# One decoder layer on one core: the table of token pairs per expert from 0/1 matrices, counts in six matmuls, queries rotated for all tiles at once

**Profiler page.** The page is one execution under the profiler, slowest core; times in us unless marked ns, Lnnn a source line. Parts: engine busy times, 40 slices in busy tenths (PEclk is TensorE's granted clock), DMA queues, the critical chain, the costliest instruction groups (busy, mean ns, idle before and its releaser), DMA issues. The chain is left out here.

```text
span 1331.0 us, 29451 instructions
## 1 busy us (share of the span) xinstructions
PE 1125.9 (85%) x12777; PEld 781.7 (59%) x12777; DVE 556.8 (42%) x1227; ACT 258.5 (19%) x617; POOL 256.4 (19%) x311
## 2 busy tenths in 40 slices
PE   2899997898989888889989889996199999999980
PEld 0444454666665656666665656456088888777750
DVE  1221036637475655647484653333122222222227
ACT  2120003222312122221223121322011111111112
POOL 3000010323141413223231411000411121211110
PEclk9899977796969799796969698996599999999995
DMA  9854451868494858778494858505279999999915
GB/s 333 296 219 179 135 193 35 314 237 324 166 360 179 324 188 306 281 258 334 181 352 170 341 181 286 188 0 202 68 229 346 323 330 314 337 328 323 324 59 201
DMA packets 130126, 324.19 MB, mean 244 GB/s; under 512 B 21685, under 2 KB 89093, under 8 KB 109410
## 3 DMA queue, kind: packets, MB, share of 16 engines
q0 software_dynamic: 28768, 165.20, 33.4%
q1 hardware_dynamic: 93346, 127.71, 28.7%
q10 hardware_dynamic: 7904, 29.73, 6.1%
HBM read 319.20 MB, written 19.66 MB: 255 GB/s over the span
## 5 line engine op out<-in xcount | busy, mean ns | idle before, releaser
L938 PE MATMUL ps<-region 128*32 128x128 f32 (+9 forms) x11580 | 967.0, 371 | 116.7 <-DVE region L1848 36.4
L938 PEld LDWEIGHTS ps<-region 128*32 128x32 f32 (+2 forms) x11580 | 648.4, 131 | 400.1 <-issue 284.2
L941 PE MATMUL ps<-region 128*128 128x128 f32 (+6 forms) x1197 | 192.8, 293 | 54.7 <-DMA region<-h_rows,region 24.2
L941 PEld LDWEIGHTS ps<-region 128*128 128x128 f32 (+6 forms) x1197 | 142.8, 153 | 113.7 <-issue 92.3
L1848 DVE STREAM_TRANSPOSE region<-region 128x1024 f32<-128x1024 f32 x128 | 151.2, 1221 | 5.4 <-DVE region L1904 5.1
L525 POOL DMA_INDIRECT region<-in_cache_fox_v_dram,region x64 | 59.9, 936 | 290.0 <-PE ps L938 197.1
L2132 DVE COPY region<-ps 128x768 f32<-128x768 f32 x32 | 30.6, 958 | 191.4 <-PE ps L941 191.4
L525 POOL DMA_INDIRECT region<-in_cache_fox_k_dram,region x64 | 60.3, 941 | 252.1 <-PEq L1007 136.9
L608 POOL DMA_INDIRECT y_rows<-region x32 | 29.9, 936 | 250.3 <-ACT region L895 198.5
L770 ACT ACTIVATE region<-ps,region 128x128 f32<-128x128 f32 (+3 forms) x64 | 33.7, 527 | 222.7 <-DVE region L1886 142.6
L2141 DVE COPY region<-ps 32x256 f32<-32x256 f32 x96 | 41.0, 427 | 65.4 <-PE ps L938 64.6
(11 more groups left out here) (253 smaller groups left out, 543.4 us busy)
## 6 DMA issues: line engine op xcount, KB each, us to landing
region<-in_w_gate_dram SPq DMA_DIRECT2D x32, 1024.0 KB, 10.6
region<-in_w_up_dram SPq DMA_DIRECT2D x32, 1024.0 KB, 15.4
region<-in_w_down_dram ACTq DMA_DIRECT2D x28, 1024.0 KB, 12.4
region<-in_w_ada_dram SPq DMA_DIRECT2D x12, 2048.0 KB, 13.5
region<-in_w_in_dram SPq DMA_DIRECT2D x3, 2048.0 KB, 8.2
region<-in_x_prompt_dram SPq DMA_DIRECT2D x2, 2048.0 KB, 10.7
region<-in_w_o_dram SPq DMA_DIRECT2D x4, 1024.0 KB, 7.4
region<-in_w_down_dram SPq DMA_DIRECT2D x4, 1024.0 KB, 10.9
```

The costliest lines, as they stand in the source:

```text
L938: return pe.matmul(out, l, r, start=start, stop=stop, skip_group_check=True)
L941: return pe.transpose(out, in_, ident[0:in_.shape[0], 0:in_.shape[0]])
```

**Timings so far.**

| what | value |
|---|---|
| median of 3 runs (lowest to highest) | 1327.27 us (1327.15 to 1331.8) |
| the profiled execution: its time, its span | 1332.87 us, 1331.0 us |
| TensorE busy (matmuls) | 1125.9 us, 85% of the span |
| VectorE, ScalarE, GpSimd busy | 556.8 us, 258.5 us, 256.4 us |
| DMA | 324.19 MB, mean 244 GB/s |
| last router logit leaves PSUM (VectorE L2019) | 907.47 us |
| first expert matmul that reads gathered rows | 962.90 us |
| DVE waits for PE ahead of the first copy of an expert's rows | 25.06 us |

**Reference program.**

```python
def rope(x, pos):                    # queries' rotary part, 8 heads x 32
    ...
    x1, x2 = xf[..., :half], xf[..., half:]
    return jnp.concatenate([x1 * cos - x2 * sin, x2 * cos + x1 * sin], axis=-1)

def project_inputs(h, pos, lw):
    ...
    q_nope, q_rope = q[..., :QK_NOPE], q[..., QK_NOPE:]
    q_abs = jnp.einsum('bshn,hcn->bshc', q_nope, lw['w_uk'])
    q_rope = rope(q_rope, pos)
    ...

def hier_moe(h, lw):
    p_grp = jax.nn.softmax(t @ lw['w_group_router'] + lw['b_group_router'], axis=-1)
    g_idx = jnp.argmax(p_grp, axis=-1)
    g_w = jnp.take_along_axis(p_grp, g_idx[:, None], axis=1)[:, 0]
    e_logits = jnp.einsum('td,dge->tge', t, lw['w_expert_router']) + lw['b_expert_router']
    e_sel = jnp.take_along_axis(e_logits, g_idx[:, None, None], axis=1)[:, 0]
    top_w, top_i = lax.top_k(jax.nn.softmax(e_sel, axis=-1), TOP_K)
    top_w = top_w / jnp.sum(top_w, axis=-1, keepdims=True)
    ...
    for g in range(N_GROUPS):        # silu(t W_gate) * (t W_up), W_down, weighted and summed
        ...
```

**Modification.** The pair table is computed on chip. The counts of all 5 tiles come from one matmul of the triangle with all tiles' choices side by side and five matmuls of ones with shifted ranges of columns, instead of 20 matmuls of 32 columns. Two 0/1 matrices per choice (which slot, which expert, the latter multiplied by the pair's number less the number for an empty slot) are multiplied by TensorE in ten accumulating matmuls, and VectorE makes the two index tables from the product. The ten scattering stores and their positions are kept for the overflow branch alone; the positions are computed after the first expert's rows are copied. Several VectorE operations of the routing on 4 groups become one; ScalarE loads the table of Exp earlier and does the two exponentials ahead of copies of `h2`. In the preparation, the rotation of the queries is six operations on all tiles instead of six per tile and stands ahead of the copies of `qabsT`, a transpose by TensorE moves between the products, and VectorE's first two key transposes of the first sequence stand in the preparation.

```diff
--- before.py
+++ after.py
+    tab["rank"] = np.tile(np.arange(CAP), (P, 1))
+    tab["pair_less_empty"] = tab["pair"] - EMPTY
...
+        hit = [split(sb(NT * CAP, plus(EW, 3072 + NT * CAP * j)), b=CAP) for j in range(2)]
+        marked = [split(sb(NT * EXP, plus(EW, 4096 + NT * EXP * j)), b=EXP) for j in range(2)]
+        in_expert = [rtmp[7][:, NT * j:NT * j + NT] for j in range(2)]
...
-            pool.wait_ge(sem("placed"), 1)
-            pool.wait_ge(sem("const2_in"), 16)
-            pool.tensor_copy(placei[:, :, :], placef[:, :, :]).then_inc(sem("placei"), 1)
-            pool.tensor_copy(olisti, olistf).then_inc(sem("olist"), 1)
-            pool.wait_ge(sem("placei"), 1)
-            pool.wait_ge(sem("const2_in"), 32)
-            for t in range(NT):
-                for j in range(2):
-                    pool.indirect_dma_start(out=slot_rows, in_=C2["pair"][0:rows[t], j * NT + t:j * NT + t + 1], in_offset=None,
-                                            out_offset=bass.IndirectOffsetOnAxis(ap=placei[0:rows[t], j, t:t + 1], axis=0)
-                                            ).then_inc(sem("scattered"), 16)
-            pool.wait_ge(sem("scattered"), 32 * NT)
-            pool.dma_start(tabf, slot_rows[0:EXP * CAP, :].rearrange("(p n) o -> p (n o)", p=CAP)).then_inc(sem("scattered"), 16)
-            pool.wait_ge(sem("scattered"), 32 * NT + 16)
-            pool.tensor_scalar(tokf, tabf, float(TOK), -float(TOK), ALU.is_ge, ALU.mult).then_inc(sem("placei"), 1)
-            pool.wait_ge(sem("placei"), 2)
-            pool.tensor_tensor(tokf, tokf, tabf, ALU.add).then_inc(sem("placei"), 1)
-            pool.wait_ge(sem("placei"), 3)
-            pool.tensor_copy(toki, tokf).then_inc(sem("placei"), 1)
-            pool.tensor_copy(pairi, tabf).then_inc(sem("placei"), 1)
-            pool.wait_ge(sem("placei"), 5)
+            pool.wait_ge(sem("table"), 2)
...
+                if n == 1:
+                    pool.wait_ge(sem("placed"), 1)
+                    pool.tensor_copy(placei[:, :, :], placef[:, :, :]).then_inc(sem("placei"), 1)
+                    pool.tensor_copy(olisti, olistf).then_inc(sem("olist"), 1)
...
             with pool.If(flag > 0):
+                pool.wait_ge(sem("placei"), 1)
+                pool.wait_ge(sem("const2_in"), 32)
+                for t in range(NT):
+                    for j in range(2):
+                        pool.indirect_dma_start(out=slot_rows, in_=C2["pair"][0:rows[t], j * NT + t:j * NT + t + 1], in_offset=None,
+                                                out_offset=bass.IndirectOffsetOnAxis(ap=placei[0:rows[t], j, t:t + 1], axis=0)
+                                                ).then_inc(sem("scattered"), 16)
+                pool.wait_ge(sem("scattered"), 32 * NT)
+                pool.nop().then_inc(sem("placei"), 1)
...
+            act.activation(rtmp[7][:, 39:40], C["quarter"], ACT.Exp)
             modulate_tile(NT - 1)
 
             def h2_copy(t):
                     act.wait_ge(sem("x1_done"), NT)
                 act.activation(h2r[t][0:rows[t], :], hbank(t)[0:rows[t], :], ACT.Copy).then_inc(sem("h2_a"), 1)
 
-            h2_copy(0)
             act.wait_ge(sem("router_d"), 1)
             act.activation(rtmp[1][:, 0:NT * NG], rtmp[1][:, 0:NT * NG], ACT.Exp).then_inc(sem("router_a"), 1)
-            for t in range(1, 4):
-                h2_copy(t)
+            h2_copy(0)
+            h2_copy(1)
             act.wait_ge(sem("router_d"), 2)
             act.activation(rtmp[3], rtmp[3], ACT.Exp).then_inc(sem("router_a"), 1)
-            h2_copy(4)
+            for t in range(2, NT):
+                h2_copy(t)
...
-            cnt_ps = split(bank(3)[:, 0:(NT + 1) * EXP], b=EXP)
-            for t in range(NT + 1):
-                for u in range(min(t + 1, NT)):
-                    w = C["negtri"][:, 0:P] if u == t else C["negtri"][:, P:2 * P]
-                    l = mm(cnt_ps[:, t, :], w, both[:, u, :], u == 0, u == min(t, NT - 1))
+            cnt_ps = bank(3)[:, 0:(NT + 1) * EXP]
+            flat_both = both.rearrange("p t e -> p (t e)")
+            mm(cnt_ps[:, 0:NT * EXP], C["negtri"][:, 0:P], flat_both, True, False)
+            for d in range(1, NT + 1):
+                l = mm(cnt_ps[:, d * EXP:(NT + 1) * EXP], C["negtri"][:, P:2 * P], flat_both[:, 0:(NT + 1 - d) * EXP], False, d == NT)
             l.then_inc(sem("cnt_ps"), 1)
 
             pe.wait_ge(sem("routing"), 2)
-            tr(bank(2)[:, 0:P], over).then_inc(sem("over_ps"), 1)
+            for j in range(2):
+                for t in range(NT):
+                    l = mm(bank(2)[0:CAP, 0:EXP], hit[j][:, t, :], marked[j][:, t, :], j == 0 and t == 0, j == 1 and t == PT)
+            l.then_inc(sem("table"), 1)
+
             pe.wait_ge(sem("routing"), 3)
-            mm(bank(2)[:, P:P + 1], C["negtri"][:, 0:P], overT[:, 0:1])
-            mm(bank(2)[:, 2 * P:3 * P], overT, C["negtri"][:, 0:P]).then_inc(sem("over_ps"), 1)
+            tr(bank(6)[:, 0:P], over).then_inc(sem("over_ps"), 1)
             pe.wait_ge(sem("routing"), 4)
-            mm(bank(2)[:, 0:OVER], C["negtri"][:, P:2 * P], osel).then_inc(sem("over_ps"), 1)
-            pe.wait_ge(sem("placed"), 1)
+            mm(bank(6)[:, P:P + 1], C["negtri"][:, 0:P], overT[:, 0:1])
+            mm(bank(6)[:, 2 * P:3 * P], overT, C["negtri"][:, 0:P]).then_inc(sem("over_ps"), 1)
+            pe.wait_ge(sem("routing"), 5)
+            mm(bank(7)[:, 0:OVER], C["negtri"][:, P:2 * P], osel).then_inc(sem("over_ps"), 1)
+            pe.wait_ge(sem("table"), 2)
...
+            def first_blocks(c):
+
+                dve.wait_ge(sem(f"slot{c}"), 16)
+                for h in range(2):
+                    dve.transpose(kTs[:, c * CJ + 2 * h:c * CJ + 2 * h + 2, :].rearrange("p a n -> p (a n)"),
+                                  slot[c][:, 2 * h:2 * h + 2, :].rearrange("p a n -> p (a n)")).then_inc(sem("k_blocks"), 1)
...
+            first_blocks(0)
...
-            def rotate_q(t):
-                cb = lambda v: v[:, t:t + 1, :].broadcast_to([P, H, 16])
-                t3 = [v[:, 0:H, :] for v in tmp]
-                s1, s2 = q4[:, t, :, 0:16], q4[:, t, :, 16:32]
-                then(tt(t3[0], s1, cb(cos), ALU.mult))
-                then(tt(t3[1], s2, cb(sin), ALU.mult))
-                then(tt(t3[2], s2, cb(cos), ALU.mult))
-                then(tt(s2, s1, cb(sin), ALU.mult))
-                then(tt(s1, t3[0], t3[1], ALU.subtract))
-                then(tt(s2, s2, t3[2], ALU.add))
-
             dve.wait_ge(sem("prep_taken"), cnt[0])
             q4 = qr.rearrange("p t (h n) -> p t h n", h=H)
+            t3 = [v.rearrange("p (t h) n -> p t h n", h=H) for v in tmp]
+            s1, s2 = q4[:, :, :, 0:16], q4[:, :, :, 16:32]
+            cosb, sinb = [v.unsqueeze(2).broadcast_to([P, NT, H, 16]) for v in (cos, sin)]
+            tt(t3[0], s1, cosb, ALU.mult)
+            tt(t3[1], s2, sinb, ALU.mult)
+            then(tt(t3[2], s2, cosb, ALU.mult))
+            then(tt(s2, s1, sinb, ALU.mult))
+            tt(s1, t3[0], t3[1], ALU.subtract)
+            then(tt(s2, s2, t3[2], ALU.add))
+            cp(qrrep[0:RS, :, :].rearrange("p h (r n) -> p h r n", r=4), q4[0:RS, PT].unsqueeze(2).broadcast_to([RS, H, 4, R])).then_inc(sem("repeated"), 1)
             dve.wait_ge(sem("qabs_ps"), 1)
             qs4 = qabsT.rearrange("p (a u) n -> p a u n", u=2)
             then(cp(qs4[:, :, 0, SEQ:TOK], split(bank(3, H // 2 * RS), b=RS)))
             cp(qs4[:, :, 1, SEQ:TOK], split(bank(7, H // 2 * RS), b=RS)).then_inc(sem("qabs"), 1)
-            for p in range(H // 2):
-                rotate_q(p)
-                qabs_out(p)
-            rotate_q(PT)
-            cp(qrrep[0:RS, :, :].rearrange("p h (r n) -> p h r n", r=4), q4[0:RS, PT].unsqueeze(2).broadcast_to([RS, H, 4, R])).then_inc(sem("repeated"), 1)
+            dve.memset(consts1[:, 0:1], -1.0)
+            dve.memset(consts1[:, 1:2], -MLA_SCALE)
+            dve.memset(qd, 0.0)
+            dve.memset(fqTa[64:64 + H, :], 1.0)
+            qabs_out(0)
+            first_blocks(1)
+            qabs_out(1)
             out_of(cp(qrT4s[:, :, :], split(turn()[:, 0:H * RS], b=RS)))
+            qabs_out(2)
+            qabs_out(3)
             dve.wait_ge(sem("prep_taken"), cnt[0])
 
-            then(dve.memset(consts1[:, 0:1], -1.0))
-            then(dve.memset(consts1[:, 1:2], -MLA_SCALE))
-            then(dve.memset(qd, 0.0))
-            then(dve.memset(fqTa[64:64 + H, :], 1.0))
...
+                    if b == 0 and c < 2:
+                        return
...
-            for g in range(NG):
-                dst = es if g == 0 else t8
-                then(tt(dst, l8[:, :, g, :], hotg[:, :, g:g + 1].broadcast_to([P, NT, NE]), ALU.mult))
-                if g:
-                    then(tt(es, es, t8, ALU.add))
+            of_group = scr32.rearrange("p t (g e) -> p t g e", g=NG)
+            then(tt(of_group, l8, hotg.unsqueeze(3).broadcast_to([P, NT, NG, NE]), ALU.mult))
```

(79 more changed lines are left out.)

**Predicted.** The prediction took the kernel to be latency-bound where changed: TensorE waits for a serial chain between router logits and first expert. Its terms 26 + 5 + 2.5 = 33.5 us took 1327.3 to 1294 us, 8 times in 10 between 1288 and 1302.

**After the run.** New time over old: 0.9719, so faster.

The changed kernel took 1289.41 us (median of 4, 1287.62 to 1291.84) against 1329.2 us (median of 4, 1327.15 to 1331.8) for the kernel before in the same rounds; the ratio is 0.9719 with a 95% interval of 0.9697 to 0.9741, which is 37.4 us (34.4 to 40.3) of 1329.2. Later, beside other runs, the same unaltered kernel took 1288.81 us against 1324.29 us: ratio 0.9744, interval 0.9689 to 0.9800. The kernel before alone had medians of 1329.2, 1324.29 and 1321.21 us in three groups of runs, so a difference of a few us between totals of different groups says little. Stages are therefore read from the traces. In the page of the kernel before, the DMA engines are at 2 tenths, not 1, in the slice from 932 to 965 us (67 GB/s from 931.7 to 965 us).

A forecast was written before the change was run, and what follows sets the result against it.

The forecast's parts named there:

- 12.3 us from the 0/1 choices: Routing, choices to first gather: counts about 3 us, places 3.2, table 4.3, small operations and GpSimd's start 1.7, instead of 35.8.
- the gather's start 28.5 us earlier: End of the routing: the first gather of expert rows starts near 929.7 us instead of 958.39.
- The 32 experts would take as long as before and only start earlier: Expert stage: cadence of about 9.6 us per expert stays, TensorE busy throughout, and the DMA keeps its lead.
- The 0/1 choices 5.5 us earlier: Start of the routing: choices ready at about 917 us instead of 922.55, by an earlier exponential and grouped VectorE operations.
- grouped operations: VectorE in the routing: two operations of 0.32 us replace seven or eight small ones, three times, saving 1.5 to 2 us.
- The first exponential: ScalarE in the routing: done ahead of a copy and table load, it ends at 908.2 us, some 3.9 us earlier.
- The counts of earlier tokens in 6 matmuls (12 instructions) instead of 20 (40), 3 us for 8.74: TensorE in the routing: counts in 12 instead of 40 instructions take about 3 us for 8.74.
- The table's 20 matmul instructions at 0.218 us each, 4.3 us: TensorE in the routing: the pair table's 20 instructions cost the same 0.218 us each, 4.3 us together.
- 2 to 3 us more for the first gather, as it meets the prefetched weights: Before the experts: the earlier gather meets the last prefetched weights; its landing, 4.5 us before, takes 2 to 3 more.
- From the last logit to the first expert matmul 26 us less in sum: Routing and first gather: 28.5 us earlier start less 2 to 3 us slower landing leaves 26 us.
- The preparation of the queries and keys 5 us shorter: Before the loop: VectorE's rotations, about 9 us, leave the stretch from 208.20 us; its end comes near 219, 5 us earlier.
- 2.5 us of the 4.7 us of key transposes in the first sequence: First sequence of the loop: two pairs of key transposes are already done, and 2.5 us of their 4.7 should count.
- The sum: Whole kernel: 26 us routing, 5 preparation and 2.5 key transposes make 33.5 us, 1327.3 to 1294 us.

**Why the prediction held, and where its steps were off.**

**The main cause.** The change gained 37.4 us of 1329.2 (ratio of times 0.9719). The largest part, 15 to 17 us, comes from the pair table, which lists for every expert the rows that GpSimd gathers, and which no longer goes through DRAM. From the counts to the first gather of rows there were 27.0 us before (8.5 of positions on VectorE, the rest GpSimd's ten scattering stores, their landing, the read-back and index arithmetic) and 8.0 after (2.8 on VectorE, 3.4 for ten matmuls, 20 instructions, on TensorE, 1.8 for five small operations and GpSimd's start). With the path through DRAM alone put back the kernel took 1305.49 us, against 1288.81 us for the changed kernel beside it, and its trace shows 26.8 us again. The forecast had 12.3 us from the 0/1 choices (which expert each token takes) to the first gather, instead of 35.8; it took 11.1. It put the gather's start 28.5 us earlier, near 929.7 us, but its own terms (5.5 and 35.8 less 12.3) add up to 29.0 us and about 929.4. Measured from the last logit the gather started 29.9 us earlier.

**The 32 experts would take as long as before and only start earlier.** Right. From the first expert matmul to the last copy of results it took 327.1 us before and 325.8 after, and with the table put back, where they start 15 us later behind the last logit, 327.6.

**The 0/1 choices 5.5 us earlier** (exponential ahead of a copy, with its table loaded before; grouped operations). Measured 5.2: from the last logit 15.1 us before, 9.9 after. The first exponential gave 3.9 us, as forecast, and the grouped operations 2.0. The forecast had two operations in place of seven or eight, three times; it was two in place of seven once, and one in place of four twice. The second exponential cost 0.7 us more than before, a wait that the forecast didn't have: it is issued behind two copies of `h2`, and the second of these (1.02 us from 895.39 us) was still running when its input was ready at 895.53 us. No run put the exponentials or the grouped operations back alone, so these shares are read from the two traces. The load of the Exp table takes 1.28 us and now stands at 881.42 us, where ScalarE waits anyway. The Trainium skill ("ScalarE: Activation LUTs", "What ACT_TABLE_LOAD costs") gives about 1283 ns for the load itself; the trace agrees. The same section of the Trainium skill adds about 1380 ns of drain to every switch of tables. In the kernel before the load started at 910.57 us, 0.02 us behind the copy ahead of it, and the exponential at 911.86, 1.29 us later, so these rows show no drain.

**The counts of earlier tokens in 6 matmuls (12 instructions) instead of 20 (40), 3 us for 8.74.** Right in size, 2.98 us, and 1.62 in a repetition at twice the clock. But the gain isn't paid out in full, while the forecast counted it whole beside a fixed term for the slower gather: with the 20 matmuls back, the time from the last logit to the experts grew by 1.8 to 3.6 us only, as the later gather met hardly any weights any more (4.2 us instead of 8.2).

**The table's 20 matmul instructions at 0.218 us each, 4.3 us.** Mis-sized: 3.41 us, 0.17 each. The price came from the counting matmuls, whose weights have 128 columns; these have 96. Both move 32 columns, at half clock. No run varied the weights' columns alone.

**2 to 3 us more for the first gather, as it meets the prefetched weights.** Right in mechanism, a little small: 8.2 us against 4.5, so 3.7 (3.0 when the same kernel ran again). With the fourth expert's prefetch held back until the gather had landed it took 4.1 us. That kernel took 1284.48 us, 4.3 us less than the changed kernel beside it, a difference that the totals alone don't settle. The Trainium skill ("DMA: Bandwidth & Descriptors", "Issuing engines are not separate DMA queues") says that DMAs from all issuing engines run on the same 16 DMA engines and interleave. GpSimd's gather and SyncE's weights did so here: from 919 to 920 us in the first trace the DMA records of the gather's queue moved 82 GB/s and those of the weights' queue 205.

**From the last logit to the first expert matmul 26 us less in sum.** Measured 26.2 (55.4 to 29.2). That it is so close is in part luck: the gather started about 1 us earlier than the forecast's terms give, and landed about 1 us slower.

**The preparation of the queries and keys 5 us shorter.** Measured 5.7: 42.8 to 37.1 us, and 42.7 again with it put back, where the kernel took 1294.55 us.

**2.5 us of the 4.7 us of key transposes in the first sequence.** Two pairs of key transposes moved out of the loop's first sequence, and half of their time was to count. In proportion this is the step that was off most: 1.5 us (61.6 to 60.1). Before, TensorE had waited only 0.65 us for the first pair and worked beside the second; with both gone, VectorE's next work waited 2.34 us for TensorE, whose 80 instructions from 218.06 us took 7.23 us. The rows, before and then after:

```profile
229.18 6.21 PE L938 MATMUL ps<-region 128*32 128x128 f32 x72 [0.65 <-DVE region L1848]
...
218.06 7.23 PE L939 MATMUL ps<-region 128*128 128x64 f32 x80
```

**The sum.** Forecast 33.5 us and 1294 us. The changed stages give 33.4, as 1 us too much in the first sequence stands against 0.7 too little in the preparation. The measured medians differ by 39.8 us beside the first runs (37.4 by the ratio, 34.4 to 40.3) and by 35.5 when the unaltered kernels ran again. So the first gain lies a little above the forecast's 33.5. The 8 to 9 us more in the first pair of traces lie in code that wasn't touched: 2.6 us ahead of GpSimd's first gather of the loop's keys, at 181.31 us, and 5.9 between the second sequence and the last logit. The second of these varied by 3.3 us among six traces with the same code there, and by 2.5 between two with the old preparation; whether the new preparation has a part of 2 or 3 us in it isn't settled. So the forecast was right in its main mechanism and in its sum, with terms that missed by up to 1.2 us in both directions, and no missing term was shown for the distance from 1294 to 1289.41.

**What to carry to other kernels.**

A small permutation table built by scattering to DRAM cost one issue per store and a round trip here, 27.0 us from the counts to the first gather, and nothing hid it at the stage boundary; the product of two 0/1 matrices on TensorE brought that to 8.0 us. After such a wait is cut, look at what was prefetched behind it: the first transfer of the next stage may now meet it. Holding the last prefetch back (one wait) made the first gather 3.4 to 4.1 us faster here, and gave nothing in the kernel with its old 20 counting matmuls, where the gather came later. For the same reason gains ahead of that transfer need not add: read each from where the next wait ends.

**What the runs showed of the hardware.**

A gather of up to 96 rows of 4 KB, with a second one 1.3 us behind it, took 4.1 to 4.5 us from issue to the first matmul on its rows with the DMA engines nearly idle, and 7.5 to 8.3 us in three traces among about 340 GB/s of weights. Most of the difference stands ahead of its first byte: the first DMA record of its queue comes 1.6 to 1.8 us behind the start of the issue in the five traces with nearly idle engines, and 4.6 to 4.7 us in the three others. From there on the two share: when the changed kernel ran again the gather had landed at 921.0 us, and in the two microseconds behind that the weights' queue still moved 260 and 327 GB/s, the gathers' 53 and 0. So the gather doesn't queue behind all that was issued before it.

A scattering store of 128 single values from GpSimd came every 1.27 us (0.97 busy, 0.30 of issue), so ten of them cost 12.3 us for 544 x 2 numbers in all.

The same 12 counting instructions (up to 160 columns) took 2.98 us at a granted clock of 0.50 (1.2 GHz) and 1.62 us at 1.00 (2.4 GHz), in two executions of one program. TensorE transposed `h2` ahead of them in both, and the clock rose to full during the transposes; in the first it had fallen 0.05 us before the counts began, in the second it fell only after them. Five of the eight traces have the counts at half clock, three wholly or partly at full. So a short serial piece can differ by 1.4 us between executions, and a stage that holds one should be compared at the same clock.
